# Input layouts by slab and tile, the second tile's load and norm moved ahead, and the last tile's final norm rearranged

## What was changed

1. The host hands over every large input in the order in which the kernel reads it: a slab of weights as 128 rows of 2048 contiguous fp32 (8 KB), a token tile of x and of the output as 128 rows of 8 blocks of 512 (16 KB), `pT` and `w_ple` likewise. The loads and stores move the same bytes into the same places.
2. SyncE issues `x_in1` to `x_in3` when the last piece of tile 0 has landed and no longer waits for the first slab. GpSimd issues the third and fourth slab when the first has landed.
3. In layer 0 the sums of the next tile stand behind c = 0 on TensorE, its squares ahead of the sigmoid of c = 0 on ScalarE, and its multiplications behind the product of c = 0 on VectorE.
4. During the last tile of the last layer VectorE does the multiplications of the tile before for its blocks 0 to 3 only; blocks 4 to 7 come behind the last tile's own operations. ScalarE runs an `Ln` on one column ahead of the last two squares. The last tile is stored block by block, in 8 DMAs.

```diff
+F_APPLY = {3: (0, 1), 4: (2,), 5: (3,)}
+F_LATE = (4, 5, 6, 7)
...
-    xT_d = nc.dram_tensor("xT", [D, S], F32, kind="ExternalInput").ap()
-    w_in_d = nc.dram_tensor("w_in", [DEPTH, D, 8192], F32, kind="ExternalInput").ap()
-    out_d = nc.dram_tensor("outT", [D, S], F32, kind="ExternalOutput").ap()
+    xT_d = nc.dram_tensor("xT", [TT, 128, NJ * TW], F32, kind="ExternalInput").ap()
+    w_in_d = nc.dram_tensor("w_in", [DEPTH, 32, 128, 2048], F32, kind="ExternalInput").ap()
+    out_d = nc.dram_tensor("outT", [TT, 128, NJ * TW], F32, kind="ExternalOutput").ap()
...
     def sp_program(e):
...
+        def rows(d, tt):
+            return d[tt].rearrange("p (j b) -> p j b", b=TW)
+
         for j in range(0, NJ, 2):
-            e.dma_start(out=xT[:, 0, j:j + 2, :], in_=xv[:, j:j + 2, ts(0)]).then_inc(*sig("x_first%d" % j, by=16))
+            e.dma_start(out=xT[:, 0, j:j + 2, :], in_=rows(xT_d, 0)[:, j:j + 2, :]).then_inc(*sig("x_first%d" % j, by=16))
...
-        q.wait_ge(*slab_landed("in", 0, 512))
+        q.wait_ge(*at("x_first%d" % (NJ - 2)))
         for tt in range(1, TT):
-            e.dma_start(out=xT[:, tt, :, :], in_=xv[:, :, ts(tt)]).then_inc(*sig("x_in%d" % tt, 0, by=16))
+            e.dma_start(out=xT[:, tt, :, :], in_=rows(xT_d, tt)).then_inc(*sig("x_in%d" % tt, 0, by=16))
...
-        for j in range(0, NJ, 2):
-            q.wait_ge(*at("h", DEPTH, "final", TT - 1, j + 1))
-            e.dma_start(out=ov[:, j:j + 2, ts(TT - 1)], in_=xT[:, TT - 1, j:j + 2, :]).then_inc(*sig("out", TT - 1, j, by=16))
-        q.wait_ge(*at("out", TT - 1, NJ - 2))
+        for j in range(NJ):
+            q.wait_ge(*at("h", DEPTH, "final", TT - 1, j))
+            e.dma_start(out=rows(out_d, TT - 1)[:, j, :], in_=xT[:, TT - 1, j, :]).then_inc(*sig("out", TT - 1, j, by=16))
+        q.wait_ge(*at("out", TT - 1, NJ - 1))
...
     def pool_program(e):
...
         def load_in(l, c0):
-            load(("in", l, c0), w_in_d[l, :, c0:c0 + 256].rearrange("(kc p) j -> p kc j", p=128), 256)
+            load(("in", l, c0), w_in_d[l, c0 // 256])
...
         load_in(0, 512)
         load_in(0, 0)
-        for j in range(NJ // 2, NJ, 2):
-            q.wait_ge(*at("x_first%d" % j))
+        q.wait_ge(*slab_landed("in", 0, 512))
         load_in(0, 512 + 256)
         load_in(0, 256)
...
     def pe_program(e):
...
-                if c == A_NORM and tt < TT - 1 and (l == 0 or tt == 0):
+                if tt < TT - 1 and (c == 0 if l == 0 else (tt, c) == (0, A_NORM)):
                     norm_sums(l, "mix", tt + 1 if l == 0 else TT - 1)
...
     def act_program(e):
...
             for tt, c in a_order(l):
+                if l == 0 and c == 0 and tt < TT - 1:
+                    for j in range(NJ):
+                        square(l, "mix", tt + 1, j, at("x_in%d" % (tt + 1), 0))
                 t = tf_slot(("d_g", l, c, tt))
...
-                if c == A_NORM and tt < TT - 1 and (l == 0 or tt == 0):
-                    if l == 0:
-                        for j in range(NJ):
-                            square(l, "mix", tt + 1, j, at("x_in%d" % (tt + 1), 0))
+                if tt < TT - 1 and (c == 0 if l == 0 else (tt, c) == (0, A_NORM)):
                     root(l, "mix", tt + 1 if l == 0 else TT - 1)
...
+                if (l, tt) == (DEPTH - 1, TT - 1):
+                    e.activation(out=TF[:, 0, 0:1], in_=epsc[:, 0:1], func=AF.Ln)
                 for j in (NJ - 2, NJ - 1):
                     square(nl, nst, tt, j, at("d_x", l, "ple", tt, j))
...
     def dve_program(e):
...
                 if l == 0:
-                    if c == A_NORM and tt < TT - 1:
+                    if c == 0 and tt < TT - 1:
                         norm(l, "mix", tt + 1)
...
-                        norm_step(nl, nst, tt - 1, j)
+                        norm_step(nl, nst, tt - 1, j, F_APPLY if (l, tt) == (DEPTH - 1, TT - 1) else N_APPLY)
+        for j in F_LATE:
+            normed(DEPTH, "final", TT - 2, j)
         norm(DEPTH, "final", TT - 1)
```

More of the change, by code:

```diff
@@ L295, in sp_program @@
             for tt in range(TT):
-                src = xv[:, :, ts(tt)] if l == 0 else xs_d[l - 1, tt].rearrange("p (j b) -> p j b", b=TW)
+                src = rows(xT_d, tt) if l == 0 else rows(xs_d[l - 1], tt)
                 e.dma_start(out=xT[:, tt, :, :], in_=src).then_inc(*sig("x_in%d" % tt, l + 1, by=16))
@@ L327, in load @@
             cnt.slot[key] = s
-            dst = ring[:, s, :].rearrange("p (a b) -> p a b", b=cols)[:, 0:src.shape[1], :]
-            e.dma_start(out=dst, in_=src).then_inc(*sig("ring%d" % s, *key, by=16))
+            e.dma_start(out=ring[:, s, :], in_=src).then_inc(*sig("ring%d" % s, *key, by=16))
         def load_in(l, c0):
-            load(("in", l, c0), w_in_d[l, :, c0:c0 + 256].rearrange("(kc p) j -> p kc j", p=128), 256)
+            load(("in", l, c0), w_in_d[l, c0 // 256])
         def load_branch(l, k, i):
-            load(("br", l, k, i), w_br_d[l, k, :, i * 512:i * 512 + 512].rearrange("(kc p) j -> p kc j", p=128), 512)
+            load(("br", l, k, i), w_br_d[l, k, i])
         def load_gates(l, k, branch=True):
@@ L377, in pool_program @@
             for half in range(2):
-                src = w_in_d[l, half * 512:half * 512 + 512, 3584:4096]
-                load(("v", l, half), src.rearrange("(kc p) j -> p kc j", p=128), 512)
+                load(("v", l, half), w_in_d[l, 14 + half])
             load_in(l, 3072)
@@ L399, in pool_program @@
             for jp in range(NJ // 2):
-                load(("pg", l, jp), w_pg_d[l, :, jp * 256:jp * 256 + 256].rearrange("(kc p) j -> p kc j", p=128), 256)
+                load(("pg", l, jp), w_pg_d[l, jp])
     def pe_program(e):
@@ L1124, in by_chunk, with by_slab @@
     return by_phase(a.reshape(*a.shape[:-1], a.shape[-1] // 128, 128)).reshape(a.shape)
-def _f32(a):
-    return np.ascontiguousarray(a, dtype=np.float32)
+def by_slab(w, kcs, cols):
+    w = np.asarray(w, np.float32)
+    lead = w.shape[:-2]
+    n = len(lead)
+    w = w.reshape(*lead, w.shape[-2] // (128 * kcs), kcs, 128, w.shape[-1] // cols, cols)
+    w = w.transpose(*range(n), n, n + 3, n + 2, n + 1, n + 4)
+    return np.ascontiguousarray(w.reshape(*lead, -1, 128, kcs * cols))
 def prep_shared(inp):
+    w_in = by_slab(inp["w_in"], 8, 256)
+    w_in[:, 14:16] = by_slab(np.asarray(inp["w_in"], np.float32)[:, :, 3584:4096], 4, 512)
     vecs = np.zeros((128, DEPTH, NV), np.float32)
@@ L1174, in prep_shared @@
     return {
-        "w_in": _f32(inp["w_in"]), "w_branch": _f32(inp["w_branch"]), "w_out": _f32(inp["w_out"]),
-        "w_up": _f32(inp["w_up"]), "w_down": _f32(inp["w_down"]), "w_ple": _f32(inp["w_ple"]),
-        "w_ple_gate": _f32(inp["w_ple_gate"]),
+        "w_in": w_in, "w_branch": by_slab(inp["w_branch"], 4, 512), "w_out": by_slab(inp["w_out"], 8, 256),
+        "w_up": by_slab(inp["w_up"], 8, 256),
+        "w_down": by_slab(inp["w_down"], 8, 256).reshape(DEPTH, 4, 4, 128, 2048),
+        "w_ple": by_slab(inp["w_ple"], 2, 1024).reshape(DEPTH, 128, 2048),
+        "w_ple_gate": by_slab(inp["w_ple_gate"], 8, 256),
         "vecs": np.ascontiguousarray(vecs.reshape(128, DEPTH * NV)), "wsT": wsT, "poolw": poolw, "bs": bs,
@@ L1195 @@
     res = run_bass_kernel_spmd(nc, in_maps, core_ids=list(range(B)))
-    out = [res.results[b]["outT"].reshape(D, S // 128, NP, CHUNK).transpose(1, 3, 2, 0).reshape(S, D) for b in range(B)]
+    out = [res.results[b]["outT"].reshape(TT, 128, NJ, 4, NP, CHUNK).transpose(0, 3, 5, 4, 2, 1).reshape(S, D)
+           for b in range(B)]
     return np.stack([np.ascontiguousarray(o) for o in out], axis=0).astype(np.float32)
```

40 lines of the change are left out of this document (19 added, 21 removed).

## The computation

```python
for i in range(DEPTH):
    h = rms_norm(x, norm_mix[i])
    x = x + mixer_block(h, w_in[i], ..., w_branch[i], w_out[i])
    h = rms_norm(x, norm_mlp[i])
    x = x + jnp.square(jax.nn.relu(h @ w_up[i])) @ w_down[i]
    h = rms_norm(x, norm_ple[i])
    x = x + (p[i] @ w_ple[i]) * jax.nn.sigmoid(h @ w_ple_gate[i])
return rms_norm(x, norm_final)
```

## Baseline

| | us |
|---|---|
| median of 3 runs (lowest to highest) | 5311.9 (4748.8 to 5505.67) |
| the profiled execution | 4748.9 |
| its span on the slowest core (4740.1 to 4746.9 over the cores) | 4746.9 |
| TensorE busy | 4652.5 (98%) |
| VectorE busy | 2640.5 (56%) |
| ScalarE busy | 1489.2 (31%) |
| mean granted TensorE clock of every core | 0.997 |

### Its profile

The page is one execution under the profiler, slowest core; times in us unless marked ns, Lnnn a source line. Parts: engine busy times, 40 slices in busy tenths (PEclk is TensorE's granted clock), DMA queues, the critical chain, the costliest instruction groups (busy, mean ns, idle before and its releaser), DMA issues.

```text
span 4746.9 us, 64054 instructions; the slowest of 8 cores (4740.1 to 4746.9 us)
## 1 busy us (share of the span) xinstructions
PE 4652.5 (98%) x22168; PEld 2153.4 (45%) x22596; DVE 2640.5 (56%) x3858; ACT 1489.2 (31%) x2440; POOL 289.4 (6%) x346
## 2 busy tenths in 40 slices
PE   6999999999999999999999999999999999999998
PEld 2544444444454444444445444444444444444443
DVE  3748554436674855434667575544476666554447
ACT  3361231114344123111535312311252621231125
POOL 0000000000000000000000000000000000000000
PEclk9999999999999999999999999999999999999999
DMA  6452434232524342432263424433235332433222
GB/s 122 67 86 38 96 44 63 36 41 45 120 41 78 41 104 34 65 39 38 58 116 44 71 36 104 58 41 41 36 77 98 61 53 36 107 49 41 37 31 80
DMA packets 404807, 293.12 MB, mean 62 GB/s; under 512 B 73104, under 2 KB 381968, under 8 KB 401424
## 3 DMA queue, kind: packets, MB, share of 16 engines
q0 software_dynamic: 316512, 178.35, 29.9%
q1 hardware_dynamic: 87984, 110.65, 7.1%
HBM read 416.96 MB, written 50.33 MB: 98 GB/s over the span
## 4 chain that ended last, share of the span: by engine, by line
PE 93%; DVE 3%; issue 2%; ACT 1%; DMA 1%; DVEq 0%; ACTq 0%; SPq 0%; POOLq 0%
PE ps L426 52%; PE ps L483 23%; PE ps L465 9%; PE ps L565 2%; PE ps L554 2%; PE ps L434 1%; DVE hT_sb L797 1%; PE ps L516 1%; DVE TF_sb L1076 1%; DMA x_sb<-xT 1%; PE ps L474 1%; PE ps L608 1%; DVE x_sb L797 0%; ACT L639 0%; PE ps L572 0%
## 5 line engine op out<-in xcount | busy, mean ns | idle before, releaser
L426 PE MATMUL ps<-hT_sb,ring_sb 128*128 128x512 bf16 x12031 | 2746.5, 379 | 31.4 <-DMA ring_sb<-w_in 13.3
L426 PEld LDWEIGHTS ps<-hT_sb,ring_sb 128*128 128x128 bf16 x12288 | 1202.3, 98 | 1467.5 <-issue 26.0
L483 PE MATMUL ps<-M_sb,ring_sb 128*128 128x512 bf16 x5012 | 1106.6, 379 | 5.7
L483 PEld LDWEIGHTS ps<-M_sb,ring_sb 128*128 128x128 bf16 x5120 | 501.0, 98 | 604.1
L833 DVE TENSOR_TENSOR x_sb<-ps,x_sb 128x512 f32<-128x512 f32 x640 | 441.9, 690 | 578.6 <-PE ps L483 578.6
L752 ACT ACTIVATE TF_sb<-ps 128x512 f32<-128x512 f32 x512 | 305.7, 597 | 1234.3 <-PE ps L426 1230.9
L1055 DVE TENSOR_TENSOR M_sb<-ps,TF_sb 128x512 bf16<-128x512 f32 x512 | 352.8, 691 | 515.8 <-ACT TF_sb L752 515.8
L675 ACT ACTIVATE TF_sb<-ps 128x512 f32<-128x512 f32 x512 | 302.7, 598 | 800.5 <-PE ps L426 794.7
L820 DVE TENSOR_TENSOR TF_sb<-ps,TF_sb 128x512 f32<-128x512 f32 x384 | 264.8, 690 | 399.3 <-PE ps L465 279.4
L628 ACT ACTIVATE T_sb<-x_sb 128x512 bf16<-128x512 f32 x416 | 255.9, 627 | 382.9 <-DVE x_sb L833 210.2
L797 DVE SCALAR_TENSOR_TENSOR hT_sb<-x_sb,vecs_sb,RS_sb 128x512 bf16<-128x512 f32 x384 | 271.0, 744 | 53.3 <-ACT RS_sb L642 53.3
(11 more groups left out here) (90 smaller groups left out, 2322.2 us busy)
## 6 DMA issues: line engine op xcount, KB each, us to landing
ring_sb<-w_in POOLq DMA_DIRECT2D x128, 512.0 KB, 8.5
ring_sb<-w_up POOLq DMA_DIRECT2D x64, 512.0 KB, 5.9
ring_sb<-w_down POOLq DMA_DIRECT2D x64, 512.0 KB, 5.4
x_kept<-x_sb SPq DMA_DIRECT2D x12, 2048.0 KB, 9.1
x_sb<-x_kept SPq DMA_DIRECT2D x12, 2048.0 KB, 23.8
ring_sb<-w_branch POOLq DMA_DIRECT2D x32, 512.0 KB, 7.4
x_sb<-xT SPq DMA_DIRECT2D x7, 2048.0 KB, 30.9
a_moved<-G_sb SPq DMA_DIRECT2D x16, 512.0 KB, 9.2
```

The source lines that it names most:

```text
L426: i = e.matmul(p[:], lhsT=v[:, kc, half * 128:half * 128 + 128], rhs=hT[:, kc, ts(tt)], start=(kc == 0), stop=(kc == NJ - 1))
L483: i = e.matmul(p[:], lhsT=v[:, kc, (j % 2) * 128:(j % 2) * 128 + 128], rhs=Mb[:, kc, tt, :], start=(kc == 0), stop=(kc == NJ - 1))
```

## Measured

About level: a run takes 0.41% less time than it did.

| | before | after |
|---|---|---|
| profiled execution, us | 4748.9 | 4731.4 |
| its span, slowest core | 4746.9 | 4729.7 |
| executions, us | 4748.8 to 4752.6 (4 of 6) | 4730.2 to 4731.4 (4 of 6) |
| ratio, 95% interval | | 0.9959 [0.9942, 0.9976] |

A forecast was written before the change was run, and what follows sets the result against it. TensorE was taken as the bound, busy 4652.5 of 4746.9 us, with transfers on the path only at the start and in the last stores. Gains 12.4 + 7.2 + 0.9 = 20.5 us off 4748.9 gave 4728 us, range 4713 to 4743.

The forecast's parts named there:

- likeliest case: Whole kernel: all three parts come about as worked out, 4728 us, own range 4723 to 4734; chance 0.56.
- Part 1: Start: new layouts and load order let tile 1 begin at 51.7 instead of 64.07 us, a gain of 12.4 us.
- the 30 us that the engines need: Start: DMA time for four slabs at 3.0 us and three tiles of x at 6.0 us each.
- Rival A: Start: DMA engines are not the bound; tile 1 begins at 41 to 47, total 4717 to 4723 us; chance 0.22.
- Part 2: Layer 0, tiles 2 and 3: squares, sums and norm chain become hidden, 3.6 us per tile, a gain of 7.2 us.
- Rival C: ScalarE order or stretched cover fails: late squares, or sigmoid delaying `Ln`; total 4732 to 4736 us; chance 0.07.
- Part 3: End: stores take over as bound; 0.3 us from earlier issue plus 0.6 from faster 16 KB rows, gain 0.9 us.
- The 11.0 us that the prediction holds against a limit of memory: End: last 4.19 MB of stores take 11.0 us in the trace, against 11.7 by the skill's 358 GB/s per core.
- Everything else at nothing: After 110 us and in the last tile's 8 stores: faster slabs meet no TensorE wait, so no gain or loss.
- The 94 us of idle TensorE: Whole kernel: TensorE busy 4652.5 of 4746.9 us, so about 94 us is all to regain without fewer matmuls.
- Rival D: All weight loads: contiguous slabs collide in memory and slow down; at 15 us each, 384 us lost, 5110; chance 0.03.
- Rival B: Start: the slabs' layout does nothing; tile 1 begins at 59 to 61, total 4736 to 4738 us; chance 0.12.

The follow-up runs named there:

- Experiments 6 to 8: Changed kernel with the waits of before put back on SyncE and GpSimd (6), SyncE only (7), GpSimd only (8): 4725.9 and 4727.3, 4726.9, 4729.1 us.
- experiment 4: Changed kernel with layer 0's sums, squares and multiplications back behind c = 1: 4737.0 to 4738.8 us, ratio to before 0.9975.
- experiment 10: Changed kernel with tile 2 of the result stored in two halves, blocks 0 to 3 as soon as multiplied: 4727.7 us.
- experiment 11: Layouts of before with the change's waits, norms and end, `x_in2` and `x_in3` held until the fourth slab landed: spans of four cores 4723.7 to 4730.9 us.
- 5: Changed kernel with SyncE issuing `x_in2` and `x_in3` only when the fourth slab has landed: 4721.2 and 4722.1 us.

## Looking back

### Why the prediction was right, and where it was not

**Total and direction.** 4728 forecast, 4731.2 measured, within the likeliest case's own range of 4723 to 4734. The sum of gains was 20.5 us; the profiled executions differ by 17.5, and the mean spans of their cores by 16.4.

**Part 1, tile 1 earlier by 12.4 us: 9.3 measured** (64.07 to 54.8), 8.5 in the mean over the cores. The mechanism held: slabs and tiles of x finish in pairs, slab 4 comes last and late, TensorE waits 7.9 us for it, and the clock costs 2 us after the wait:

```profile
48.00:52.00 4.00, 4.00 (x10) 1.32 (x9) 0.69 (x1) 0.00 (x0) 0.00 (x0) 0.50 1.03 165
```

The pairs came later than forecast: slab 2 let TensorE go on at 27.6 and `x_in1` the squares at 28.5, where I had 24 to 27, and TensorE waited 2.8 us for that slab, which I had left out. The term that was mis-sized is the 30 us that the engines need. The DMA view of the changed kernel from 20 to 40 us:

```profile
q1 hardware_dynamic: 296, 4.33, 67.7%
q0 software_dynamic: 294, 1.07, 34.0%
```

A tile of x took 2.10 / 4.33 x 67.7% x 20 = 6.6 us, not 6.0, a slab 3.3, not 3.0. 4 x 3.3 + 3 x 6.6 = 33 us, and 12.3 + 33 + 2 = 47.3, which is when slab 4 landed on this core. I had taken both prices from stretches in which one of the two streams was all but alone; mixed, both cost a tenth more. Over the eight cores a slab cost 3.2 to 3.4 us and a tile 6.2 to 6.6. The packets of the two queues are as many as forecast, 296 to 294.

That the corrected sum meets 47.3 to the tenth is luck. From 12 to 16 us the slabs had the engines to themselves, though `x_in1` was issued at 12.29:

```profile
q0 software_dynamic: 113, 0.45, 97.7%
q1 hardware_dynamic: 12, 0.00, 0.4%
```

A slab cost 0.524 / 0.45 x 97.7% x 4 = 4.6 us there, with nothing beside it (3.1 to 4.9 over the cores). Why it is dearer there than later isn't shown. Slab 4 lands at 41.6 to 47.3 over the eight cores, in the mean at 44.2. That is close to the 44.5 forecast, but the time is set by the latest core.

**What part 1 got wrong in kind.** It summed layouts and order as one gain, and costed the hold of slabs 3 and 4 at nothing (covered by slab 2). Experiments 6 to 8 show that the new waits take 4.5 us away in the mean and 6.4 on the slowest cores. The layouts alone bring tile 1 to 45.9; the early x, the late slabs and, by some 2 us, the earlier sums push it back to 54.8. My own reckoning with equal numbers of packets said as much, since it let `x_in2` and `x_in3`, wanted at 55 and later, delay slabs wanted at 30. I did not ask what the sum would be with the old order. Rival A's number, 41 to 47, was that of the layouts with another order.

**Part 2, 7.2 us: measured 7.2.** 15.54 us per tile against 19.13, on every core, and experiment 4 loses it again alone. Rival C is out. The squares come in time, the sigmoid behind them too.

**Part 3, 0.9 us: measured 0.7** in the mean over the cores, and 0.6 between the two slowest. The stores are the bound at the end: the compute chain got 3.8 us shorter and nearly all of it went into a longer tail, and experiment 10 took 2.7 us off by moving a quarter of the bytes earlier. The 0.3 us from the earlier issue is there (6.3 us from the sums to the issue of tile 2's store, instead of 6.7); from that issue to the end it takes 12.4 us instead of 12.7 on the slowest cores, so the 0.6 for faster rows was mis-sized and measured 0.3. How much of that is the rows and how much the eight smaller stores stays open. The 11.0 us that the prediction holds against a limit of memory are read on one core; the spans lie 6.8 us apart, and no trace shows whether the cores really stored at the same time.

**Everything else at nothing:** right. After 110 us there is no wait for a slab, before or after. The 94 us of idle TensorE that the prediction starts from are too many: the page after counts 4671.7 us busy for the same matmuls, while the trace of before has only 22,168 records of them for 22,596 weight loads, so 428 are absent. Only the bound on all gains rests on it. GpSimd's busy time fell from 289 to 181 us and q0's packets from 316,512 to 49,248, and none of it was on the path. Rival D is out: the median landing of a `w_in` slab fell from 8.5 to 6.6 us.

**Rival A** is out by the wait for slab 4, 7.9 us on the slowest core and at least 3.1 on each of the others.

**Rival B** (the layout of the slabs does nothing) is out by experiment 11 against 5: same order, other layouts, 8.4 us at tile 1 in the mean. The layout of x changed along with it, so the prices have to tell the two apart. The DMA view of the kernel before in the same stretch, 20 to 40 us:

```profile
q0 software_dynamic: 2664, 1.29, 67.5%
q1 hardware_dynamic: 1357, 2.75, 38.6%
```

A slab cost 0.524 / 1.29 x 67.5% x 20 = 5.5 us there and 3.3 after, both for most or all of it with x beside it; over the eight cores 5.0 to 5.8 and 3.2 to 3.4. A tile of x cost 5.9 us there, and 5.9 to 6.3 over the cores, in rows of 2 KB, against 6.2 to 6.6 in rows of 16 KB. So it is the slabs' layout that pays. What in it does, the 4 KB written at once in place of 512 B, the 8 KB read at once in place of 1 KB, or where the pieces lie in memory, no run separates. By the Trainium skill (DMA: Bandwidth & Descriptors, Specifications) transfers are at line rate from 512 B up. These casting loads don't bear that out, unless it is the place in memory that costs: pieces of 512 B written (1 KB read) cost 1.6 times as much per byte as pieces of 4 KB, in the mean over the cores.

### What to carry to other kernels

When a start is bound by transfers, list them in the order in which their data is wanted, and hold back what is not wanted yet: here the load issued earlier took the engines from slabs in flight, and with as many packets from either queue the one with the longer rows got the larger part. Test a change of layout and a change of order apart; here the loss by the order hid in the gain by the layout. Compare starts over all cores: the latest core lay 3 to 4 us behind the mean, as much as some of the effects looked for. At the end ask first how many bytes are left to store when the last tile is computed: here 3.8 us less of compute chain gave 0.6 us, and storing a quarter of the bytes earlier gave 2.7.

### What the runs showed of the hardware

- With both queues at work nearly as many packets of one as of the other were moved (296 to 294 in 20 us, in 16 KB and 4 KB rows, and within 4% of that on every core): q1 got two thirds of the engines' time for four times q0's bytes.
- Rows of the profile that show the granted clock at 1.00 can hold slow matmuls:

```profile
20.00:24.00 4.00, 2.60 (x7) 0.98 (x8) 1.25 (x2) 0.00 (x0) 0.37 (x1) 1.00 1.04 270
```

  The 8 matmuls from 21.40 took 3.49 us, the 8 at 37.61 took 1.89. The first are spaced like those from 48 to 52 us, where the granted clock is 0.50 (1.2 GHz): 10 in 4 us. TensorE had stood 7.2 us before them. Whether it was the clock that slowed them no row shows.
- The first slab of the changed kernel took 8.2 us from issue to landing, and 6.5 to 8.9 over the eight cores, beside the last pieces of tile 0; over the kernel the median for `w_in` is 6.6.
